# Stick-breaking attention: the copies of the turned weights of both heads on ScalarE

**Trace summary.** The page is one execution under the profiler, slowest core; times in us unless marked ns, Lnnn a source line. Parts: engine busy times, 40 slices in busy tenths (PEclk is TensorE's granted clock), DMA queues, the critical chain, the costliest instruction groups (busy, mean ns, idle before and its releaser), DMA issues.

```text
span 3101.2 us, 38252 instructions
## 1 busy us (share of the span) xinstructions
PE 2766.1 (89%) x15940; PEld 2170.7 (70%) x15940; DVE 1762.4 (57%) x2701; ACT 1145.4 (37%) x1767; POOL 77.0 (2%) x142
## 2 busy tenths in 40 slices
PE   5999989989898868769999999996958999999995
PEld 3787767767677754357787888874436888888884
DVE  3114227788788762344565555653234677676775
ACT  5223223454656541334455555642132212222222
POOL 0000010000000000000000000000000000000000
PEclk9999999999999988979999999996988999999998
DMA  6232233223000103101001001103001111111111
GB/s 233 68 116 97 87 129 104 101 89 103 29 27 28 49 21 149 75 7 40 24 34 35 35 28 41 35 28 136 0 35 47 48 41 48 55 54 49 41 34 54
DMA packets 52154, 190.34 MB, mean 61 GB/s; under 512 B 5776, under 2 KB 6160, under 8 KB 51984
## 3 DMA queue, kind: packets, MB, share of 16 engines
q1 hardware_dynamic: 44640, 161.18, 14.8%
q0 software_dynamic: 7344, 26.74, 2.1%
HBM read 156.96 MB, written 30.93 MB: 61 GB/s over the span
## 4 chain that ended last, share of the span: by engine, by line
PE 78%; DVE 11%; ACT 4%; issue 2%; DMA 2%; SPq 0%; POOL 0%; POOLq 0%; DVEq 0%; ACTq 0%
PE bank L430 75%; DVE z L1424 1%; DVE states_hi L2379 1%; PE bank L2084 1%; PE bank L1203 1%; DMA w<-w_ada 1%; DVE z L1415 1%; DVE rows L2379 1%; DMA ow<-w_out 0%; DVE w_r L2279 0%; ACT z L1604 0%; ACT z L1606 0%; DVE z L1430 0%; DVE prod L2752 0%; PE bank L1053 0%
## 5 line engine op out<-in xcount | busy, mean ns | idle before, releaser
L430 PE MATMUL bank<-X_r,wp 128*128 128x512 f32 x1408 | 435.8, 391 | 0.0
L430 PEld LDWEIGHTS bank<-X_r,wp 128*128 128x128 f32 x1408 | 265.8, 189 | 55.5
L430 PE MATMUL bank<-hT_low,wp 128*128 128x512 f32 x704 | 275.6, 392 | 6.5 <-DVE hT_low L2754 6.5
L430 PE MATMUL bank<-h_low,wh 128*128 128x512 f32 x640 | 257.3, 402 | 11.0 <-DVE w_r L2279 5.8
L430 PE MATMUL bank<-h_high_r,w_r 128*128 128x512 f32 x640 | 253.2, 396 | 0.0
L430 PE MATMUL bank<-wd,fa 128*128 128x512 f32 x1056 | 243.3, 391 | 10.6 <-issue 9.0
L430 PE MATMUL bank<-h_high_r,wh 128*128 128x512 f32 x640 | 252.7, 395 | 0.0
L1728 DVE TENSOR_TENSOR prod<-bank,rows 128x512 f32<-128x512 f32 x208 | 142.5, 685 | 179.9 <-PE bank L430 179.8
L430 PEld LDWEIGHTS bank<-wd,fa 128*128 128x128 f32 x1056 | 199.1, 189 | 53.2 <-issue 9.4
L430 PE MATMUL bank<-h_low,w 128*128 128x512 f32 x528 | 210.0, 398 | 4.5 <-DVE w_r L1252 4.5
L430 PE MATMUL bank<-h_high,w 128*128 128x512 f32 x528 | 209.2, 396 | 0.0
(11 more groups left out here) (440 smaller groups left out, 5216.3 us busy)
## 6 DMA issues: line engine op xcount, KB each, us to landing
w<-w_ada SPq DMA_DIRECT2D x60, 512.0 KB, 4.8
w<-w_up SPq DMA_DIRECT2D x44, 512.0 KB, 3.7
w<-w_hg SPq DMA_DIRECT2D x40, 512.0 KB, 3.4
w<-w_in SPq DMA_DIRECT2D x33, 512.0 KB, 3.4
ahead_kept<-ahead POOLq DMA_DIRECT2D x29, 512.0 KB, 3.5
w<-w_down SPq DMA_DIRECT2D x22, 512.0 KB, 3.2
raw<-ahead_kept SPq DMA_DIRECT2D x9, 512.0 KB, 3.8
mixT<-mix_kept SPq DMA_DIRECT2D x8, 512.0 KB, 7.5
```

What stands on the lines that cost most here:

```text
L430: return t.e.matmul(o, lhsT, rhs, start=start, stop=stop, skip_group_check=True)
```

**Starting point.**

| what | value |
|---|---|
| time, median of 3 | 3100.72 us (3099.61 to 3100.9) |
| the profiled execution's own time | 3102.96 us |
| its span | 3101.2 us |
| PE busy over the span | 2766.1 us (89%) |
| DVE busy over the span | 1762.4 us (57%) |
| ACT busy over the span | 1145.4 us (37%) |
| first and last matmul that reads `attn_t` | 504.3 and 1140.1 us |

**Reference program.**

```python
def block(args):                                   # one block of 128 queries, all heads
    q_blk, idx = args
    q_pos = idx * Q_BLOCK + jnp.arange(Q_BLOCK)
    z = jnp.einsum('bhqd,bhkd->bhqk', q_blk, k).astype(jnp.float32) * scale
    mask = k_pos[None, :] < q_pos[:, None]
    log_1m = jnp.where(mask, jax.nn.log_sigmoid(-z), 0.0)
    after = lax.cumsum(log_1m, axis=3, reverse=True) - log_1m
    attn = jnp.where(mask, jnp.exp(jax.nn.log_sigmoid(z) + after), 0.0)
    return jnp.einsum('bhqk,bhkd->bhqd', attn.astype(v.dtype), v)
```

**Change tried.** The copy of step `s2` is made by ACT for both heads, and DVE has no part in it. The model of durations says so too, so that the order of all engines in this part of the program is computed anew from it. The weights of the streams are not changed.

```diff
@@ model1 @@
-                    "s2": lambda: ([item, ("turned", h)], [("PE", 0.1 + 0.45 * width), ("DVE" if h else "ACT", 0.15 + 0.45 * width)]),
+                    "s2": lambda: ([item, ("turned", h)], [("PE", 0.1 + 0.45 * width), ("ACT", 0.15 + 0.45 * width)]),
@@ mixers_vector @@
-                elif kind == "s2" and step[4] == 1:
-                    b = item_of[step[1:4]]
-                    width = item_shape(*step[2:4])[1]
-                    if b:
-                        v.wait_ge(av_full[1], b)
-                    v.wait_ge(*R.full(n))
-                    v.e.tensor_copy(attn_t[1][:, 0:width], R.ap(n)[:, 0:width]).then_inc(R.empty(n), 1)
@@ mixers_scalar @@
-                elif kind == "s2" and step[4] == 0:
+                elif kind == "s2":
+                    h = step[4]
                     b = item_of[step[1:4]]
                     width = item_shape(*step[2:4])[1]
                     if b:
-                        a.wait_ge(av_full[0], b)
+                        a.wait_ge(av_full[h], b)
                     a.wait_ge(*R.full(n))
-                    a.e.activation(attn_t[0][:, 0:width], R.ap(n)[:, 0:width], ACT.Copy).then_inc(R.empty(n), 1)
+                    a.e.activation(attn_t[h][:, 0:width], R.ap(n)[:, 0:width], ACT.Copy).then_inc(R.empty(n), 1)
```

**After the run.** The edit cost 0.65% of the run time.

| what | before | after |
|---|---|---|
| time, median | 3100.81 us | 3121.38 us |
| ratio, 95% interval | | 1.0065 (1.0047 to 1.0083) |
| span of the profiled execution | 3101.2 us | 3118.4 us |
| last store of the stretch (POOL) | 1154.87 us | 1183.07 us |

What follows compares the result with a forecast made beforehand. From 480 to 1140 us PE sets the end, in the worst places along with chains through DVE. About 12 us less waiting for DVE against 3.5 us more for ACT gave some 8 us less: 3092 us, range 3074 to 3119 us.

Steps and rivals of the forecast that it cites:

- The prices of the copies: 480 to 1140 us: 48 copies off DVE save about 29.5 us; 48 more on ACT add about 25.5 us.
- A fifth of the 58 us taken off DVE's queue: 480 to 1140 us: 29.5 us of copies plus 28.8 us of bank waits leave DVE; about 12 us reaches PE.
- A fuller ACT: 480 to 1140 us: PE's 13.8 us wait for ACT's last exp of the weights grows about a quarter, 3.5 us.
- The way to the other side: Recomputed order, old weights: ACT's 39.9 us before unturned banks becomes about 80; half the extra reaches PE, about 3120 us.
- A new order: Recomputed order of all engines shifts waits unrelated to the copies, either way, by about as much as the expected gain.

**Why the prediction was wrong.**

The main cause of the slowdown is the new order of the work, and not ACT as the place of the copies. The order is computed from a model of durations and fourteen stream weights; the change altered the model and kept the weights, and in the order that came out the stick-breaking part falls behind. By 980 us PE has done 348 of its 576 products with the turned weights, against 384 before, and its last items run alone after the RWKV-7 part has ended: the last store of the stretch (of whichever of the two parts ends last) is issued at 1183.07 us instead of 1154.87 us. Three runs show that it is the order. With the new order and half of the copies left on DVE the kernel is slower than with the whole change (3131.73 us, ratio 1.0095), with a like tail of 32 us. With all copies on ACT and one weight altered, that of the second head's turns from 140 to 0, it takes 3098.65 us against 3099.44 us of the kernel before, and the tail is gone. With seven weights altered it takes 3089.12 us, ratio 0.9971. A lone tail by itself is not the loss: with the seven weights the stick-breaking part also ends alone, for 20 us, but at 1151.66 us. And moving the copies alone, in the old order, is not free either: it costs 0.35%, since that order was planned for copies on DVE or since ACT answers later, which no run separates in that order.

Point by point:

- **The prices of the copies** were near, though a median times 48 is more than the sum, because the shorter copies pull the sum down. DVE was to lose 29.5 us, and its 48 copies add up to 26.6 us; ACT was to gain 25.5 us, and its copies add up to 45.2 us instead of 23.2 us. DVE's busy time from 480 to 1140 us fell from 541.96 to 502.21 us, of which a part is work moved past 1140 us.
- **A fifth of the 58 us taken off DVE's queue, about 12 us, was to reach PE as shorter waits for DVE.** This failed. All waits of PE that DVE ended, from 480 to 1140 us, add up to 27.3 us before and 40.8 us after. The lighter DVE does answer sooner where the order is the same: with the copies alone moved to ACT and the old order kept, these waits are 22.5 us, 4.8 us less, and in the new order they are 51.9 us with half of the copies on DVE and 40.8 us with none. It is the new order that lengthens them, by 18 to 25 us. The step took the old order for granted and gave the new one only an error to either side.
- **A fuller ACT was to make PE's wait for the exps longer, by 3.5 us.** That wait fell from 13.8 to 8.2 us, but the cost came elsewhere: PE waits for the copied weights. With the copies alone moved, all waits of PE that ACT ended grew from 24.3 to 37.5 us, by 13.2 us and not 3.5; in the new order they grew from 15.7 to 21.8 us. So the sum of relief and price was wrong in its sign with the order kept: 4.8 us less and 13.2 us more, where 12 less and 3.5 more were forecast, and the kernel took 3111.66 us, ratio 1.0035.
- **The way to the other side** was named with the right first half, an order computed anew with weights that were set for another load, and a price of 3120 us, beside 3121.38 us measured. Its second half was wrong: ACT's standing before unturned banks was to double from 39.9 to 80 us, and it was 34.5 us for both heads. The price came out by chance. The loss shows at the end, in a part of the program that runs alone, where PE is 22.98 of 40 us busy at a granted clock of 0.57.
- **A new order was to shift waits by about as much as the expected gain, either way.** This was the step that mattered, and it was sized too small: the order is worth 0.95% with half of the copies on DVE and 0.30% with all on ACT, 0.63% in the mean, where the expected gain was 0.3%. It was also not an even chance: the weights fitted the old split, since the plan that the program computes when it is built ended at 1099.9 us of its own time with it and at 1118.9 us with all copies on ACT.
- **The engine itself** is worth 0.35% to the worse in the old order and 0.30% to the better in the new one, nearly nothing in the mean (0.03%), though the second is not clear of noise. Read from the last store of the stretch, one execution each, ACT costs 15.0 us in the old order and gives 3.6 us in the new one, and the new order costs 31.8 us with the copies split and 13.2 us with all on ACT. What the two have in common may be a mismatch of some 10 us whenever an order planned for one engine is followed with the other. The waits fit that, but no run shows which steps of the order make it.

The Trainium skill, on the page "Perfetto Trace Analysis" under "Optimization Strategies", advises keeping the matmul engine as busy as possible and, when it waits for others, working on the engines that block the critical path. The trace agrees that PE's idle time counts here, but the end of the stretch lay where no single engine was full: in the 40 us from 1140 on DVE was busy for 21.44 us and ACT for 23.06 us, and a chain of small steps went round between them.

Two things stay open. The first is where the gain of the seven weights (0.29%) comes from: it may be DVE's relief or just a luckier order, and the new weights were not run with the copies split. The plan ends at 1099.5 us of its own time, beside 1099.9 in the kernel before, so it doesn't explain the gain, and in the profiled executions only 3.2 us of it lie before the last store of the stretch; 12.4 us lie behind it. The second is that part of the program behind the stretch, which no edit touches. It took 1946.3 us in the profiled execution before (3101.2 less 1154.9), 1935.3 us after, and 1932 to 1939 us in the runs of the four other kernels. That difference hides 11 us of the 28.2 in the comparison of the first two spans. It is spread over the later stages, and with one profiled execution of each kernel it stays open whether it belongs to the kernel or to the execution.

**What to carry to other kernels.**

Where an order of work is computed from a model, an edit to one step is an edit to the whole order: its cost is not the moved instructions' but that of the part which now ends last. Let the planner say when each part ends before and after the edit. Here the plan ended 19.0 us later in the changed kernel, 5.7 us later with one weight altered and 0.4 us earlier with seven, and the last store of the stretch came 28.2 us later, 4.7 us later and 3.2 us earlier. The plan had the ranking right and not the sizes; that the time of the changed kernel rose by 20 us, about as planned, is partly luck. And a comparison of two engines for a step is only fair when each has weights of its own: with weights kept from the split, ACT looked 0.65% worse; with one weight altered it was level.

**What the runs showed of the hardware that was not expected.**

A tail with one chain alone is dearer than its instructions: from 1151.80 to 1183.07 us, with gaps between its short bursts, PE was busy for 16.17 of 31.27 us at a granted clock of 0.50, its lower level, after 0.95 in the 660 us up to 1140. Four turns of 128x128 took 1.11 us there and 0.66 us at 1147.45 us in the same kernel, where the clock was 1.00. It is not the tail's alone: the kernel before shows 1.12 us for four such turns at 866.35 us, after 4.75 us of idle time and at a clock of 0.53, and 0.66 us at 870.22 us, at 1.00. The lines, of the kernel after and then twice of the kernel before:

```profile
1147.45 0.66 PE L1203 MATMUL bank<-fc,z 128*128 128x128 f32 x4 [1.96 <-ACT z L1610]
```

```profile
866.35 1.12 PE L1203 MATMUL bank<-fc,z 128*128 128x128 f32 x4 [4.75 <-ACT z L1617]
...
870.22 0.66 PE L1203 MATMUL bank<-fc,z 128*128 128x128 f32 x4
```

So part of an idle engine's cost is that its own work then takes longer. Over the whole stretch the loss lies in longer work as much as in waiting: of the 28.2 us by which it became longer, PE was idle for 10.3 us, and for 17.9 us it was busy with the same products, at 0.92 instead of 0.95.
